# Four of the last convolution table's eight copies on GpSimd, and ScalarE's frame wait carried by the activation

**Trace summary.** How to read it: one execution, slowest core, us unless ns; L and a number is a source line. 1 busy time by engine, 2 the same in 40 slices (tenths; PEclk the granted TensorE clock), 3 DMA queues, 4 the chain that set the end, 5 groups by cost and what they waited for, 6 DMA issues and landing times.

```text
span 275.8 us, 4992 instructions; the slowest of 8 cores (273.4 to 275.8 us)
## 1 busy us (share of the span) xinstructions
PE 252.8 (92%) x1818; PEld 139.6 (51%) x1818; DVE 176.2 (64%) x291; ACT 152.8 (55%) x270; POOL 63.0 (23%) x106
## 2 busy tenths in 40 slices
PE   4278998799999999999999989999999999999991
PEld 1177447746644464444566544544644554564440
DVE  1443146347389999999885554455666657457983
ACT  0544348889832099752299935834724560563374
POOL 0417542275600000005100002101211120137231
PEclk9999999999999999999999999999999999999997
DMA  6999999600389964545699009241333642455345
GB/s 125 321 320 339 324 308 325 183 0 2 90 134 142 243 122 115 93 99 106 154 176 191 2 1 286 96 152 45 120 142 113 268 155 77 154 228 179 127 171 228
DMA packets 23337, 44.52 MB, mean 161 GB/s; under 512 B 9681, under 2 KB 13649, under 8 KB 23186
## 3 DMA queue, kind: packets, MB, share of 16 engines
q1 hardware_dynamic: 21538, 39.03, 45.3%
q0 software_dynamic: 1488, 4.85, 10.8%
q10 hardware_dynamic: 288, 0.33, 0.3%
HBM read 38.13 MB, written 10.93 MB: 178 GB/s over the span
## 4 chain that ended last, share of the span: by engine, by line
PE 76%; DMA 8%; SPq 4%; ACT 3%; issue 3%; DVE 2%; POOL 2%; ACTq 0%
PE PS L345 39%; PE PS L454 20%; DMA XA<-xp 8%; PE PS L439 5%; PE PS L399 4%; SPq L1236 4%; PE PS L411 3%; DVE HG L813 2%; ACT HG L592 2%; PE PS L336 2%; PE PS L354 1%; PE PS L386 1%; POOL STAT L1128 1%; SPq L1233 1%; PE PS L467 1%
## 5 line engine op out<-in xcount | busy, mean ns | idle before, releaser
L345 PE MATMUL PS<-HT,WIN 128*128 128x512 bf16 x576 | 130.3, 379 | 1.2 <-ACT U L606 0.9
L345 PEld LDWEIGHTS PS<-HT,WIN 128*128 128x128 bf16 x576 | 55.5, 98 | 64.5 <-issue 1.5
L621 ACT ACTIVATE WT<-WTAB,PP 128x384 bf16<-128x384 f32 x64 | 33.9, 606 | 4.5 <-DMA WTAB<-wtab 4.5
L656 ACT ACTIVATE JUNKB<-XR 128x1024 bf16<-128x1024 f32 x12 | 12.7, 1059 | 42.7 <-DVE XR L961 42.7
L961 DVE TENSOR_TENSOR XR<-PS,XR 128x512 f32<-128x512 f32 x32 | 22.0, 689 | 18.8 <-PE PS L454 18.7
L454 PE MATMUL PS<-WOUT,PL 128*128 128x512 bf16 x128 | 32.8, 379 | 0.0
L454 PE MATMUL PS<-WOUT,MIXC 128*128 128x512 bf16 x128 | 32.8, 379 | 0.0
L813 DVE SCALAR_TENSOR_TENSOR HG<-XA,STAT,GB 128x1024 bf16<-128x1024 f32 x16 | 20.6, 1286 | 17.7 <-POOL STAT L1128 17.6
L601 ACT ACTIVATE HT<-PS 128x1024 bf16<-128x1024 bf16 x16 | 16.4, 1025 | 12.4 <-PE PS L336 12.4
L1128 POOL TENSOR_TENSOR STAT<-STAT,NEGH 128x1 f32<-128x1 f32 (+1 forms) x33 | 19.9, 603 | 2.7
L454 PEld LDWEIGHTS PS<-WOUT,MIXC 128*128 128x128 bf16 x128 | 12.5, 98 | 15.1
(11 more groups left out here) (123 smaller groups left out, 315.5 us busy)
## 6 DMA issues: line engine op xcount, KB each, us to landing
XA<-xp SPq DMA_DIRECT2D x16, 512.0 KB, 16.5
XR<-xp SPq DMA_DIRECT2D x16, 512.0 KB, 3.5
STG<-w_in SPq DMA_DIRECT2D x12, 512.0 KB, 17.7
yp<-XR SPq DMA_DIRECT2D x12, 512.0 KB, 2.8
vdram<-VST SPq DMA_DIRECT2D x4, 520.0 KB, 4.7
VS<-vdram SPq DMA_DIRECT2D x4, 520.0 KB, 6.8
WIN<-w_in POOLq DMA_DIRECT2D x2, 1024.0 KB, 19.3
WOUT<-w_out POOLq DMA_DIRECT2D x1, 2048.0 KB, 17.7
```

What stands on the lines that cost most here:

```text
L345: i = pe.e.matmul(m.PS[b][:], lhsT=weights(blk, k), rhs=m.HT[:, q, k, :], start=k == 0, stop=k == 7)
L621: act.e.activation(out=m.WT[ch % 4][:, :, j * 16:(j + 1) * 16], in_=m.WTAB[i][:], func=AF.Copy, scale=m.PP[:, 13 + j:14 + j]).then_inc(*s. ...
L656: act.e.activation(out=m.JUNKB[0:n, :], in_=y, func=AF.Square, scale=1.0 / 32.0, accum_out=stat(m, p, 2, n))._wait_ge(*s.at('res', (p, 1)) ...
```

**Starting point.**

| | before |
|---|---|
| time of the profiled execution | 276.81 us |
| span of the profiled (slowest) core | 275.8 us |
| spans of the 8 cores | 273.4 to 275.8 us |
| TensorE busy | 252.8 us (92%) |
| VectorE, ScalarE, GpSimd busy | 176.2, 152.8, 63.0 us |
| copies that make the tables (L621) | 64, mean 606 ns, 33.9 us in all |
| TensorE's wait for them (L399 on L621) | 1.6 us, once |

**Reference program.**

```python
def mixer_layer(x, ...):
    h = rms_norm(x, norm_g)
    proj = jnp.einsum('btd,de->bte', h, w_in)
    u, g_pool, v_a, v_b, g_conv = split(proj)
    # head group A: trailing-window means, mixed per channel group
    pool_out = silu(g_pool) * (einsum(multiscale_pool(u_ext), pool_mix) * pool_scale)
    # head group B: GLU, causal depthwise convolution of width 31, layer norm, pointwise product
    v = v_a * sigmoid(v_b)
    c = causal_dwconv(v_ext, dw_w, dw_b)
    c = silu(layer_norm(c, ln_g, ln_b))
    conv_out = silu(g_conv) * (einsum(c, pw_w) + pw_b)
    return x + einsum(concat(pool_out, conv_out), w_out)     # and a final rms_norm
```

**Patch.** GpSimd makes copies 4 to 7 of the last table (chunk 7) from the same compact table, after the matmuls of chunk 3 that used the buffer; TensorE waits for both makers before chunk 7. ScalarE makes the other 28 of the 32 copies. Besides, a square waits for its frames by the semaphore of the activation itself, where an instruction of its own waited ahead of it; the wait for the constants, formerly on the activation, is made once at the start.

```diff
+TABLE_POOL = (4, 5, 6, 7)
...
-            pe.wait_ge(s.at('wt', (ch, 7)))
+            pe.wait_ge(s.at('wt', (ch, 3 if ch == 7 else 7)))
+            if ch == 7:
+                pe.wait_ge(s.at('wtp', TABLE_POOL[-1]))
...
-    copies = [(ch, j) for ch in range(4, NCHUNK) for j in range(8)]
+    copies = [(ch, j) for ch in range(4, NCHUNK) for j in range(8)][:-len(TABLE_POOL)]
...
         x, n = frames_of(m, p)
-        act.wait_ge(s.at('xh') if p == 'h' else s.at('xa%d' % (p % NXA), p))
         act.e.activation(out=m.HG[hg_of(p)][0:n, :], in_=x, func=AF.Square, scale=1.0 / 32.0,
-                         accum_out=stat(m, p, 0, n))._wait_ge(*s.at('const')).then_inc(*s.up('sq', p))
+                         accum_out=stat(m, p, 0, n))._wait_ge(
+            *s.at('xh') if p == 'h' else s.at('xa%d' % (p % NXA), p)).then_inc(*s.up('sq', p))
...
     act.e.dma_start(out=m.ID32[:], in_=m.id_d).then_inc(*s.landed('id'))
+    act.wait_ge(s.at('const'))
     square(0)
...
     pool.e.dma_start(out=m.WOUT[:], in_=m.wout_d).then_inc(*s.landed('wout'))
+    pool.wait_ge(s.at('made', ('cv', 3, 1)))
+    pool.wait_ge(s.at('wtab%d' % WSLOT[7], 7))
+    for j in TABLE_POOL:
+        pool.e.tensor_scalar(out=m.WT[3][:, :, j * 16:(j + 1) * 16], in0=m.WTAB[WSLOT[7]][:],
+                             scalar1=m.PP[:, 13 + j:14 + j], scalar2=None, op0=ALU.mult).then_inc(*s.up('wtp', j))
     root_ln(0)
```

**Predicted.** The prediction took TensorE to bound the kernel at the convolution stage. From 276.6 us it took 1.6 us for the last table wait and 0.1 us for the moved frame wait, giving 274.9 us, range 273.9 to 276.2.

**Outcome.** The kernel now needs 1.1% less time.

The changed kernel took 273.64 us (median) against 276.30 us of the kernel before, timed beside it: ratio 0.9888, with a 95% interval of 0.9852 to 0.9924. A second, later comparison gave 274.19 against 276.47 us: 0.9912 (0.9895 to 0.9929). It is faster, by 2.3 to 2.7 us. Three slow executions (301.14 and 307.77 us of the changed kernel, 321.61 us of a kernel of the experiments), with a granted clock down to 0.83 on some cores, count in the medians and not in the ratios.

What follows compares the result with a forecast made beforehand.

Steps and rivals of the forecast that it cites:

- TensorE's wait of 1.6 us for the last convolution table: Before the last convolution chunk, TensorE stands for ScalarE's last two table copies; the whole 1.6 us was to go.
- GpSimd would make four copies in 5 to 7 us: After the fourth chunk's matmuls, from 146.34 us, GpSimd's four copies should be done at about 152 to 153 us.
- the moved wait for frames is worth almost nothing: Start-up squares on ScalarE: the one at 36.95 us starts 0.09 us after its DMA already; at most 0.2 us gained.
- the mis-sized term: The moved wait for frames at the start-up squares, entered in the sum as 0.1 us of gain.
- The danger that the prediction named: GpSimd's copies at the 240-element scaling's pace: 18.3 us, done at 164.7, kernel 281.8 us; slower by over 0.5%: chance 0.07.

**Why the prediction named the right main gain and missed the second one.**

**The main cause, foreseen: TensorE's wait of 1.6 us for the last convolution table is gone.** The prediction said that GpSimd would make four copies in 5 to 7 us, well before TensorE asks, and that the end would move by the whole wait. GpSimd took 4.90 us and was done 6.6 us ahead of TensorE. With the copies alone moved, the kernel went from 276.94 to 275.29 us and, on a second chip, from 276.47 to 274.70: 1.65 and 1.77 us. Behind this chunk TensorE's list of waits names nothing more, before and after, so nothing gave the gain back.

**The step that failed: "the moved wait for frames is worth almost nothing", at most 0.2 us.** It was read from the fifth frame tile's square, which already started 0.09 us after its transfer. The first square was not looked at, and it alone had something in front of it: the load of ScalarE's function table, 1.28 us. With the wait as an instruction of its own the load began at 7.50 us, when the frames had landed, and the square at 8.79; with the wait on the activation, the load began at 1.53 us and the square waited for nothing but its frames. With only the first wait put back in front, the load began at 8.22 us and the kernel took 275.23 us, as with the copies alone (275.29): of the 17 waits only the first showed an effect.

The Trainium skill, page "ScalarE: Activation LUTs", section "What ACT_TABLE_LOAD costs", gives a load about 1283 ns, and the trace agrees (1.28 us). It adds a drain of about 1380 ns for a switch; here the square started 0.01 us after the load's end, at the first load of the program, and no run here has a switch.

**The size: the mis-sized term was 0.1 us in the sum and measured between nothing and 1.0 us at the slowest core.** The prediction's gain was 1.7 us; the first comparison gave 276.30 - 273.64 = 2.66 us, so about 1.0 us is left for the early load once the copies' 1.65 us are taken off. In the second comparison the change took 274.19 us beside 274.70 us with the copies alone, 0.5 us. On a further chip, the new waits without the copies gave 277.04 us beside 276.94, nothing. The mean of the 8 cores' spans scatters less, and there the early load was worth 0.5 us alone and 0.7 us beside the copies. The range, 273.9 to 276.2 us, missed the first median by 0.3 us; with the second comparison's 274.19 us the forecast would have been inside.

**Where the rest of the 1.28 us goes: into the wait for later frames.** With the new waits alone, ScalarE stood 1.79 to 3.10 us on every core for tile 4 (mean 2.4; before, 0.9), whose transfer the program queues behind the staged weights and starts without a wait for a compute engine. With 2 MB of weights left out ahead of tile 4, ScalarE no longer stood there, and the early load was worth 274.83 - 273.54 = 1.29 us, about all of it. From the first square to the first convolution chunk a core took 125.5 us in the mean before, 126.3 us with the new waits alone, 125.9 and 126.1 us with the whole change in the two comparisons, and 125.3 us without the 2 MB: in the first comparison 0.4 us of the gain was lost there, with the waits alone 0.9 us. These are one profile each; why the frames cost less there is not settled, and the 95% interval of the first ratio (0.9852 to 0.9924) includes the second ratio, 0.9912.

**The danger that the prediction named did not come.** GpSimd's 240-element scaling of 2.86 us, taken as a possible pace for the copies (18.3 us for four), ran while VectorE worked through an instruction with both inputs in SBUF: in the trace after, that one ran from 124.83 for 2.31 us, and the scaling from 124.97 to 127.82, so it ended 0.68 us after VectorE had finished. The 2.86 us were no pace: on cores 1, 2 and 4 of the profile before, the same scaling took 0.83 us, and a small copy ahead of it or behind it, which started during that VectorE instruction, took 2.10 to 2.44 us; on the other cores these copies took 0.28 or 0.29 us. So some 2 us were lost once, by whichever GpSimd instruction started there. GpSimd's table copies ran beside VectorE instructions that take one input from PSUM, at 1.232 to 1.235 us each. The Trainium skill, page "SBUF — State Buffer", section "Who interferes with whom", says that a VectorE instruction with two SBUF inputs contends with a GpSimd instruction that reads SBUF; the traces agree, with the 2.10 to 2.86 us above, though no run here tested it by itself.

**What to carry to other kernels.**

When a wait is moved, look at the first instruction that it guards: a wait that stands as its own instruction also holds what is put between it and the activation, here a table load of 1.28 us. A gain at the front of a kernel that still streams its input reached the end here only as far as the later transfers let it. With 8 cores the one whose frames land last tends to decide: with the copies alone, first squares between 7.32 and 9.95 us went with spans between 271.9 and 275.0 us, the earliest with the shortest and the latest with the longest. A gain at the end of an engine's work just ahead of a compute-bound stretch arrived in full (1.6 us of wait, 1.65 and 1.77 us of time). For work moved to a slower engine, compare the time it has (11.8 us here) with a row of the same size that ran alone (1.20 us a copy), and look at what VectorE runs meanwhile: a row that met one of its instructions (2.86 us, 0.83 us elsewhere) gives no pace.

**What the runs showed of the hardware that was not expected.**

- In these programs ScalarE's automatic table load, which no line of the kernel asks for, starts before the wait carried by the activation that needs it (1.53 us, frames at 7.3 us), but after a wait instruction ahead of it (7.50 us).
- A square of 128 x 4 elements placed early draws the same load to the front for 0.21 us of its own.
- GpSimd scaled 128 x 384 elements by a value per partition, f32 to bf16, scattered 16 by 16, in 1.23 us, hardly more than contiguous f32 by a constant (1.20 us); ScalarE takes 0.60 us for the same copy.
- With the new waits alone the slowest core ended 1.65 us behind the mean of the 8, against 1.25 us before (276.00 - 274.35, 276.09 - 274.84); with a scatter of about 0.3 us in the first figure, a wider spread between the cores is not shown.
- The same 128 x 240 scaling took 0.83 us on GpSimd on some cores and 2.85 to 3.06 us on others of one profile; the long ones met a VectorE instruction with two SBUF inputs.
